# GpSimd clears the accumulator and states of the first mixer, and splits its weight rests into four operations

**Profile.** The page is one execution under the profiler, slowest core; times in us unless marked ns, Lnnn a source line. Parts: engine busy times, 40 slices in busy tenths (PEclk is TensorE's granted clock), DMA queues, the critical chain, the costliest instruction groups (busy, mean ns, idle before and its releaser), DMA issues.

```text
span 3638.4 us, 54641 instructions
## 1 busy us (share of the span) xinstructions
PE 3367.4 (93%) x23312; PEld 2257.0 (62%) x23312; DVE 1772.8 (49%) x2916; ACT 975.8 (27%) x1825; POOL 459.5 (13%) x807
## 2 busy tenths in 40 slices
PE   7989998998999998999999979888798998999999
PEld 5778877873444435877877733322345755678887
DVE  4677357742000014788886430111347688644543
ACT  3522242232100013466664021100136311320000
POOL 1133113300111000000000000000030568000000
PEclk8999999999999998999999989999998999999999
DMA  6332333158999992122112669999830222331331
GB/s 261 101 98 65 121 120 98 45 225 306 400 395 403 382 372 107 70 82 92 60 59 71 208 266 416 416 416 416 293 93 2 70 66 62 91 118 55 120 105 58
DMA packets 335970, 655.15 MB, mean 180 GB/s; under 512 B 75504, under 2 KB 264944, under 8 KB 278256
## 3 DMA queue, kind: packets, MB, share of 16 engines
q1 hardware_dynamic: 323024, 627.40, 47.1%
q0 software_dynamic: 7200, 18.35, 1.7%
q10 hardware_dynamic: 5504, 5.90, 0.5%
HBM read 622.23 MB, written 29.36 MB: 179 GB/s over the span
## 4 chain that ended last, share of the span: by engine, by line
PE 73%; DVE 11%; DMA 10%; ACT 4%; issue 2%; POOL 1%; SPq 0%; ACTq 0%; DVEq 0%; POOLq 0%
PE ps L1909 13%; PE ps L2234 12%; PE ps L1919 5%; PE ps L1500 4%; PE ps L1505 4%; PE ps L1496 4%; DMA arena<-moe_w_up 3%; PE ps L2438 2%; PE ps L2435 2%; PE ps L2446 2%; PE ps L1837 2%; DVE arena L4060 2%; DMA arena<-moe_w_down 2%; DMA arena<-moe_w_gate 1%; PE ps L2011 1%
## 5 line engine op out<-in xcount | busy, mean ns | idle before, releaser
L1909 PE MATMUL ps<-arena 128*64 128x512 f32 x1560 | 363.6, 603 | 36.0 <-DMA arena<-moe_w_down 14.4
L1909 PE MATMUL ps<-deep,arena 128*64 128x512 f32 x1512 | 350.2, 600 | 22.2 <-DMA deep<-moe_w_up 8.9
L1496 PE MATMUL ps<-h_second,w_rest 128*128 128x512 f32 (+1 forms) x1088 | 360.3, 348 | 2.0 <-DVE h_second L3323 1.7
L3750 DVE SCALAR_TENSOR_TENSOR arena<-arena,ps 128x512 f32<-128x512 f32 (+1 forms) x48 | 30.2, 657 | 594.9 <-PE ps L1909 594.9
L1909 PEld LDWEIGHTS ps<-arena 128*64 128x64 f32 x1560 | 105.2, 137 | 261.1 <-issue 194.3
L1909 PEld LDWEIGHTS ps<-deep,arena 128*64 128x64 f32 x1512 | 102.2, 137 | 234.6 <-issue 187.1
L1496 PEld LDWEIGHTS ps<-h_second,w_rest 128*128 128x128 f32 x1088 | 206.2, 190 | 30.2 <-DVE h_second L3323 3.8
L1500 PE MATMUL ps<-h_first,w_rest 128*128 128x512 f32 (+1 forms) x576 | 204.1, 370 | 2.1 <-DVE arena L3266 1.5
L4060 DVE TENSOR_TENSOR arena<-arena,ps 128x512 f32<-128x512 f32 x86 | 58.4, 687 | 256.4 <-ACT arena L3238 141.0
L2649 ACT ACTIVATE w_rest<-arena 128x1024 fp32r<-128x1024 f32 (+1 forms) x88 | 124.9, 1440 | 102.3 <-DMA arena<-w_in 77.0
L4060 DVE TENSOR_TENSOR arena<-arena 128x512 f32<-128x512 f32 (+3 forms) x182 | 139.2, 804 | 5.9 <-ACT arena L3104 2.3
(11 more groups left out here) (592 smaller groups left out, 7037.8 us busy)
## 6 DMA issues: line engine op xcount, KB each, us to landing
deep<-moe_w_up SPq DMA_DIRECT2D x74, 1024.0 KB, 11.3
arena<-moe_w_gate SPq DMA_DIRECT2D x71, 1024.0 KB, 13.9
arena<-moe_w_down SPq DMA_DIRECT2D x70, 1024.0 KB, 13.5
deep<-moe_w_down SPq DMA_DIRECT2D x58, 1024.0 KB, 8.9
deep<-moe_w_gate SPq DMA_DIRECT2D x57, 1024.0 KB, 9.7
arena<-moe_w_up SPq DMA_DIRECT2D x54, 1024.0 KB, 10.3
arena<-ada_w SPq DMA_DIRECT2D x48, 1024.0 KB, 7.1
arena<-w_in SPq DMA_DIRECT2D x44, 512.0 KB, 4.0
```

Of the source, the lines that this page charges most:

```text
L1496: rests = lambda k: pe.matmul(out, wh[:, k, cols_], hT_lo[k][:, x], start=False, stop=(tail_from is not None and k == KD - 1))
L1909: mm = pe.matmul(out if len(w.shape) == 2 else out.rearrange("p (g c) -> p g c", c=CW), x, w_, **flags)
```

**Old kernel.**

| what | value |
|---|---|
| profiled execution | 3640.1 us, span 3638.4 us |
| granted TensorE clock, mean | 0.97 |
| busy, share of the span | PE 93%, DVE 49%, ACT 27%, POOL 13% |
| the mixer of the change | about 90 to 770 us of the span, most of slices 1 to 8 of 40 |
| share of the chain that ended last | PE 73%, DVE 11%, DMA 10%, ACT 4%, POOL 1% |
| L1229, GpSimd's rest of a 128x2048 chunk | 8 in the mixer, 4.51 to 4.63 us each |
| GpSimd idle ahead of the second low inverse | 21.17 us, until 202.84 us, for DMA arena<-low_in |

**Task.**

```python
def gated_delta_scan(q, k, v, g, beta, s0):
    ...
    sol = lax.linalg.triangular_solve(eye + lower, rhs, left_side=True, lower=True, unit_diagonal=True)
    u, w = sol[..., :dv], sol[..., dv:]
    ...
    def step(S, inp):
        q_i, k_i, u_i, w_i, a_i, g_i = inp
        v_new = u_i - jnp.einsum('bhck,bhkv->bhcv', w_i, S)
        o = (jnp.einsum('bhck,bhkv->bhcv', q_i * jnp.exp(g_i)[..., None], S)
             + jnp.einsum('bhij,bhjv->bhiv', a_i, v_new))
        g_last = g_i[..., -1]
        S = (S * jnp.exp(g_last)[..., None, None]
             + jnp.einsum('bhck,bhcv->bhkv', k_i * jnp.exp(g_last[..., None] - g_i)[..., None], v_new))
        return S, o
    S, o = lax.scan(step, s0, (qc, kc, u, w, attn, gcum))

def gdn_mixer(...):
    ...
    o = (of + _rev(ob)).astype(h.dtype)
    o = rms_norm(o, norm_g) * jax.nn.silu(z)
    return o.reshape(b, t, GDN_VW) @ w_out, sf, sb
```

**Modification.** GpSimd clears `S` and `oT` after the first low inverse of each group, `oT` in four operations of 128x768 and each `S` in one of 128x512, once the modulation rows that share `oT` have been read. `rY` isn't cleared any more. TensorE waits for the clearing before it first reads `S`, and VectorE before the first `states`. The eight rests of the mixer that GpSimd makes are each made in four operations of 512 columns. Three later waits on the same semaphore count two more.

```diff
@@ -1228,12 +1228,27 @@
                 high, low = parts_of(item)
                 g.do(pool.tensor_tensor(low, slot_view(item), high.bitcast(F32), ALU.subtract), s.w_rest_pool)
 
+            def chunk_rest_in_pieces(item):
+
+                pool.wait_ge(s.w_lead, SPLITS.index(item) + 1)
+                high, low = (x.rearrange("p a b -> p (a b)") for x in parts_of(item))
+                whole = slot_view(item).rearrange("p a b -> p (a b)")
+                for c in range(0, CHUNK, 512):
+                    c = slice(c, c + 512)
+                    g.do(pool.tensor_tensor(low[:, c], whole[:, c], high[:, c].bitcast(F32), ALU.subtract), s.w_rest_pool if c.stop == CHUNK else None)
+
             for hg in range(GH // HG):
-                chunk_rest(FIRST_GIN[hg])
+                chunk_rest_in_pieces(FIRST_GIN[hg])
                 for n in range(hg * PAIRS, (hg + 1) * PAIRS):
                     low_inverse(n)
+                    if n % PAIRS == 0:
+                        pool.wait_ge(s.ada_cols, ADA_GDN[hg][5] + 1)
+                        for d in range(2):
+                            g.do(pool.memset(S[d], 0.0))
+                        for j in range(HG):
+                            g.do(pool.memset(oT[:, j, :], 0.0), s.mask_done if j == HG - 1 else None)
                 for item in (("gz", hg, 0), ("gz", hg, 1), ("gout", hg, 0)):
-                    chunk_rest(item)
+                    chunk_rest_in_pieces(item)
 
             def slot_numbers(l):
 
@@ -1698,6 +1713,7 @@
                     if p:
                         pe.wait_ge(s.r_state, 2 * (n - 1) + u + 1)
                     else:
+                        pe.wait_ge(s.mask_done, MASKS + hg + 1)
                         pe.wait_ge(s.r_kvs, 2 * n + u + 1)
                     for j in range(HG):
                         mm = pe.matmul(ps[:, b + 1, heads[j]], k_[:, j, chunk(p, u)], S[u][:, j, :], start=True, stop=True)
@@ -2623,7 +2639,7 @@
             norm_sums(4, (XSET,), gain2)
             norm_spread(4, (XSET,))
             values()
-            pe.wait_ge(s.mask_done, MASKS + 10)
+            pe.wait_ge(s.mask_done, MASKS + 10 + GH // HG)
             queries_keys()
             compress()
             attention()
@@ -3566,10 +3582,6 @@
                     scores(1, u)
                     keys(1, u)
                 dve.wait_ge(s.gp_act, 24 * hg + 24)
-                v.do(dve.memset(oT, 0.0))
-                for d in range(2):
-                    v.do(dve.memset(S[d], 0.0))
-                    v.do(dve.memset(rY[d], 0.0))
                 for p in range(PAIRS):
                     ahead = p + 2 < PAIRS
                     if ahead:
@@ -3578,6 +3590,8 @@
                     if p == 0:
                         for b in range(ADA_GAP[hg], ADA_GAP[hg] + 2):
                             ada_out(b)
+                    if p == 1:
+                        dve.wait_ge(s.mask_done, MASKS + hg + 1)
                     if p:
                         states(p - 1, 0)
                     for u in units:
@@ -3738,7 +3752,7 @@
                 for j in range(4 if l == 0 else 0):
                     r = slice(CAPC * j, CAPC * j + CAPC)
                     v.do(dve.tensor_scalar(sum_c[r, :], turned_c[r, 1, :], 4.0, float(j), ALU.mult, ALU.add))
-                dve.wait_ge(s.mask_done, MASKS + 1 + l)
+                dve.wait_ge(s.mask_done, MASKS + GH // HG + 1 + l)
                 v.settle()
 
             def experts(l):
@@ -4402,7 +4416,7 @@
                         split(f[:, i % 8, :], tile_of(f_hi, i), tile_of(f_lo, i), s.ff_hid)
 
             two_norms()
-            dve.wait_ge(s.mask_done, MASKS + 10)
+            dve.wait_ge(s.mask_done, MASKS + 10 + GH // HG)
             s5_prepare()
             queries_keys()
             compress()
```

**Effect.** The kernel needs nearly the same time, 0.2% more.

The changed kernel takes 3649.93 us (median of 20 runs, 3642.71 to 3653.97), the kernel before 3642.86 us (20 runs, 3634.49 to 3650.15): a ratio of 1.002, 95% interval 1.0014 to 1.0026, so some 7 us more. The profiled execution has a span of 3647.5 us.

What follows compares the result with a forecast made beforehand. The row of low inverses on SyncE and GpSimd was to bound step 5, so instead of some 9.6 + 8 us only 3.4 and 1.4 us, 4.8 in all, are gained: 3639.0 us, range 3632 to 3645.

Steps and rivals of the forecast that it cites:

- pieces of 512 columns should cut that stall: State update: pieces of 1.1 us each should cut GpSimd's stall of 3.3 us, and two like it in the second group.
- the old stalls: VectorE's waits beside GpSimd's gate chunk rests: 3.3 us at a state update, two like it in the second group.
- The row of low inverses: Inverses on SyncE and GpSimd, started from keys written before the clearing: doesn't move, so TensorE waits for it at step 5.
- the gain under that bound: At step 5, `level_update` at 333.4 instead of 336.84 and 707.4 instead of 708.77: gains of 3.4 and 1.4 us.
- The 2.73 us: Second group: from the last transfers' issue by 703.07 us to the start of `level_y` at 705.80, where TensorE already waits.
- The rival named for the other side: GpSimd's clearings delay VectorE's last convolutions, the keys and the inverses by up to 5 us per group: 3649 us; slower, chance 0.06.

**Why the prediction was wrong.**

The forecast was 3639.0 us, a gain of 4.8 us; the kernel became some 7 us slower, 3649.93 us against 3642.86.

**The main cause.** Just ahead of step 5 of each group VectorE was locked out by GpSimd for the whole length of both gate chunks' rests, eight operations in one run: one 128x512 product took 10.76 us instead of 0.69 in the first group, one four-column copy 9.23 us instead of 1.88 in the second, and TensorE idled 9.71 us behind the first. Measured at one VectorE operation against the same one of the kernel before, the first group went from 3.2 us early to 5.0 us late there and the second from 2.1 to 9.3 us late, losses of 8.2 and 7.2 us, more than the 3.6 and 2.8 us that the stretches ahead had won. Three experiments show it. With the rests of the gate chunks moved behind this stretch the kernel took 0.9976 of the time before. The changed kernel with nothing added but a wait of GpSimd ahead of the run of pieces took 0.9981 of the time before, and with a wait at each piece 0.9971; in both no VectorE operation of that stretch took over 1.8 us. So the gain that the change was made for is there, 7 to 11 us, once VectorE isn't locked out.

**Step that failed: "pieces of 512 columns should cut that stall".** The prediction took it that a waiting VectorE gets its turn when a piece ends. In this run it didn't: VectorE waited through all eight pieces, 1.25 us each (put at 1.1). With the pieces alone and the clearing left on VectorE, four of them that began after a wait of GpSimd did give way (VectorE's operations took 1.59 and 1.26 us, where one had taken 3.96), four that followed GpSimd's copy directly didn't (a copy took 2.00 us, past the start of the fourth), and the kernel's time didn't measurably change (ratio 1.0003). So whether a piece gives way can't be assumed from its size. The Trainium skill, page "SBUF — State Buffer", section "Who interferes with whom", says that a VectorE instruction with two SBUF inputs contends with a GpSimd instruction that reads SBUF, and that the port pair which the two share is an exclusive lock; for VectorE's two-port modes it adds "Whoever issues first gets the shared pair for the whole instruction". For a single instruction of GpSimd the trace agrees (the product of 3.96 us ended 0.5 us after a rest of 4.51 us did). For a run of them the measurement differs and decides: seven later instructions of GpSimd passed a VectorE instruction that was already waiting.

**What was left out: the collision moves with the clearing.** The prediction took the old stalls as given and asked how far they shrink. But with 4.8 us off VectorE's path, it comes to its SBUF operations of that stretch while the first rest is starting: in the first group its first copy came 4.3 us after the start of the rest before, and 0.6 us ahead of it now. Of these 4.9 us VectorE's 3.2 us are the larger part, and the rest started 1.7 us later. And ScalarE makes the second chunk's leading part (ready at 326.77) before the first rest is over. The gap of 3.6 us that GpSimd had between its two rests closes, and the short stalls become one long one. That alone, with whole rests and no pieces, gave a stall of 9.34 us and a kernel of 1.0012 of the time before. So the clearing's gain was spent by its own side effect.

**What held, and where it was misplaced.** The clearing took 4.78 us off the path of each group, and the keys ahead of it didn't move. The row of low inverses on SyncE and GpSimd does bound TensorE: with the rests made later, TensorE waited 3.57 us ahead of step 5 for the inverses in the first group and 2.18 us in the second. But the prediction had TensorE reach step 5 some 4.8 us earlier and meet the row only there. In the changed kernel TensorE waited for that row's transfers in five earlier steps too, 7.3 us in all, and in none in the kernel before, so only 3.6 and 2.8 us of the gain were left ahead of the rests.

**A floor that was read wrongly.** The prediction put the gain under that bound at 3.4 and 1.4 us, 4.8 in all: the last transfers' issue, 2.73 us for their return, and `level_update` 1.6 us behind. With the gate rests made later it measured 3.4 us in the first group (from 1.0 to 4.4 us early) but 6.5 in the second (from 4.1 to 10.6 us early), in one quick execution, and 8.7 us on the whole kernel by all its runs. The 2.73 us were taken from the second group of the kernel before, where TensorE was said to wait already. It wasn't; the product of `level_y` followed TensorE's own products without a gap:

```profile
704.81 1.06 PE L1732 MATMUL ps<-arena 128*128 128x128 f32 x8
705.80 1.15 PE L1645 MATMUL ps<-arena 64*64 64x64 f32 x32
```

Where TensorE did wait, with the rests made later, the return took 1.97 and 2.30 us. And the row of low inverses, said not to move, became shorter there: from the last operation of its first inverse to that of its sixth took 694.33 - 547.67 = 146.7 us before and 686.32 - 543.33 = 143.0 us in that run, and its last transfers were issued 1.1 us sooner after it. These three (3.7, 1.1 and 0.4 us) come to 5.2 us, about the difference between 6.5 and 1.4. That the first group's 3.4 us came out is in part luck: there the last transfers were issued 1.0 us later after the inverse, came back 0.8 us sooner than assumed, and `level_update` followed 1.2 us behind instead of 1.6.

Most of the shorter row is GpSimd's own work. Each of the inverses after a group's first took 11.4 to 12.1 us in both kernels with the clearing on VectorE, and 11.1 in all five with the clearing moved, 3 us less in the sum of five. In the kernel before small GpSimd operations waited for VectorE products that read two operands in SBUF, as here, where one of 0.22 us takes 0.67:

```profile
602.20 0.69 DVE L3539 TENSOR_TENSOR arena<-arena 128x512 f32<-128x512 f32 x1 [0.82 <-PE ps L1732]
```

```profile
602.30 0.67 POOL L1211 TENSOR_TENSOR arena<-arena 64x15 f32<-64x15 f32 x1
```

With VectorE some 5 us earlier the two no longer met. In the first group the transfers between the inverses took as much longer, and the row kept its length (144.8 and 145.0 us); why they did isn't shown.

**The rival named for the other side had the right time, 3649 us, by luck.** It had GpSimd's clearings delay the keys by up to 5 us in each group. They did hold VectorE's convolution up for 3.95 us instead of 0.61, but idle time of VectorE right behind absorbed it: the keys were 0.4 us late, as much as ahead of the group.

**What to carry to other kernels.**

Before work is moved off VectorE's path onto GpSimd, or simply taken away ahead of a GpSimd stretch, line up what VectorE will then be doing when GpSimd's long operations run: an earlier VectorE can meet them where it had missed them. Cutting a GpSimd operation into pieces limits a stall only if VectorE really gets in between; look in the timeline for a VectorE operation that spans several of them, and if there is one, let GpSimd wait ahead of the run or between the pieces, or put the run where VectorE reads PSUM. And a floor set by a second chain (here transfers and small GpSimd operations) caps what is won on the first, in every step and not only at the end; whether it is waited for is read from the idle time ahead of the operation, not from the distance between two starts.

**What the runs showed of the hardware that was not expected.**

A run of GpSimd operations can keep VectorE out for its whole length. It did so over eight pieces of 1.25 us (10.76 us), over two rests of 4.5 us (9.34 us) and over six clearings of 0.52 to 0.73 us (3.95 us for a 128x769 operation with one operand in SBUF). Each of these runs had started 0.03 to 0.06 us before the end of the GpSimd copy ahead of it. Runs that began after a wait of GpSimd let VectorE in between operations, and none of its operations there took over 1.8 us. What decides is not a gap between the pieces: with one wait ahead of the run the pieces followed one another as before, and VectorE got in. That holds for the long stalls; it isn't a full rule, as in the kernel with whole rests one four-column copy got in after the first of two rests of such a run, and the trace doesn't show why. The other way round, small GpSimd operations wait for VectorE products with two operands in SBUF (0.67 us instead of 0.22). VectorE operations that read PSUM went on under the rests at their usual 0.34 us (128x128) and 0.68 us (128x512).

The stall seems to have cost TensorE's clock too. The stretches around step 5 of both groups, before and then changed: the stretch, its length, busy us of PE, PEld, DVE, ACT and POOL, the granted clock, the DMA share and GB/s.

```profile
320.00:350.00 30.00, 25.73 (x388) 24.21 (x385) 20.89 (x45) 7.82 (x14) 10.63 (x8) 0.94 0.15 33
690.00:720.00 30.00, 23.80 (x383) 21.89 (x380) 22.61 (x45) 7.22 (x13) 12.94 (x16) 1.00 0.14 32
```

```profile
320.00:350.00 30.00, 18.07 (x281) 16.87 (x281) 24.80 (x38) 4.19 (x5) 12.67 (x19) 0.83 0.14 32
690.00:720.00 30.00, 20.21 (x305) 18.85 (x300) 22.54 (x33) 5.71 (x9) 17.02 (x33) 0.89 0.14 32
```

After TensorE's idle time the granted clock was 0.83 and 0.89 of full speed instead of 0.94 and 1.00: more of each stretch ran at 1.2 GHz and less at 2.4. From the end of the second product (334.11 + 0.69) to the state update at 339.44 the first group needed 4.6 us, where the kernel before needed 3.1 us (from 327.36 + 0.69 to 331.18) and the one with a pause at each piece 3.0 us (from 320.81 + 0.69 to 324.54). So of the 8.2 us lost there some 1.5 us fit the lower clock and not the stall's own length; no run took the one away without the other.
